# First feed-forward layer: squares of the late group earlier, another first block product, state rows after the high halves, and the own layer's operand by chunks

**Profile.** One profiled execution on the slowest core, in us unless ns is written; L12 is line 12 of the kernel. 1 busy time (PEld: TensorE's weight loads), 2 busy tenths in 40 slices (PEclk: granted clock), 3 DMA queues, 4 the chain that ended last, 5 costly groups with the idle time before them and its releaser, 6 DMA issues. The chain is left out here.

```text
span 1500.7 us, 22258 instructions; the slowest of 8 cores (1488.5 to 1500.7 us)
## 1 busy us (share of the span) xinstructions
PE 1422.0 (95%) x8956; PEld 1358.7 (91%) x8956; DVE 768.4 (51%) x1207; ACT 462.2 (31%) x775; POOL 532.5 (35%) x328
## 2 busy tenths in 40 slices
PE   5999999899889999999999999999999888998998
PEld 5999998899879999999999999999998775568998
DVE  5598996407687454535445453554546454303112
ACT  6344424524444132131322223132232333221101
POOL 4569951613335243342434325253343411000000
PEclk8999999999877889999999999999999999999999
DMA  6111120210231111211112111111260049019891
GB/s 189 46 40 43 42 68 4 76 40 1 71 113 43 43 48 38 71 57 43 43 43 71 43 43 57 43 43 43 71 180 17 1 128 306 10 39 298 272 295 39
DMA packets 123426, 118.59 MB, mean 79 GB/s; under 512 B 7032, under 2 KB 113365, under 8 KB 122813
## 3 DMA queue, kind: packets, MB, share of 16 engines
q1 hardware_dynamic: 122749, 107.71, 23.8%
q0 software_dynamic: 432, 5.24, 1.0%
q10 hardware_dynamic: 144, 4.21, 0.8%
HBM read 110.95 MB, written 6.20 MB: 78 GB/s over the span
## 5 line engine op out<-in xcount | busy, mean ns | idle before, releaser
L1705 POOL TENSOR_TENSOR weight_sum<-w_raw,weight_sum 128x512 fp32r<-128x512 f32 x80 | 106.0, 1326 | 314.3 <-ACT weight_sum L1592 314.3
L63 PE MATMUL proj<-operand_hi,w_hi 128*128 128x340 f32 (+1 forms) x480 | 155.7, 324 | 4.3 <-POOL operand_lo L738 4.3
L64 PE MATMUL proj<-operand_lo,w_hi 128*128 128x340 f32 (+1 forms) x480 | 154.6, 322 | 0.0
L65 PE MATMUL proj<-operand_hi,w_lo 128*128 128x340 f32 (+1 forms) x480 | 154.5, 322 | 0.0
L329 POOL TENSOR_TENSOR w_lo<-w_raw,w_hi 128x1024 fp32r<-128x1024 f32 x42 | 107.5, 2561 | 69.0 <-ACT w_hi L324 69.0
L1705 POOL TENSOR_TENSOR w_lo<-w_raw,w_hi 128x512 fp32r<-128x512 f32 x80 | 104.9, 1317 | 68.7 <-ACT w_hi L1592 68.7
L816 DVE SCALAR_TENSOR_TENSOR tap_sum<-a_prompt,taps,tap_sum 128x1024 f32<-128x1024 f32 x89 | 114.8, 1290 | 3.1
L1438 PE MATMUL gate_bank<-operand_hi,w_lo 128*128 128x348 f32 (+1 forms) x320 | 103.6, 324 | 0.0
L1437 PE MATMUL gate_bank<-operand_lo,w_hi 128*128 128x348 f32 (+1 forms) x320 | 103.5, 323 | 0.0
L1436 PE MATMUL gate_bank<-operand_hi,w_hi 128*128 128x348 f32 (+1 forms) x320 | 103.5, 323 | 0.0
L1881 DVE TENSOR_TENSOR summed<-summed,down_bank 128x340 f32<-128x340 f32 (+1 forms) x152 | 76.0, 506 | 47.1 <-PE down_bank L65 47.1
(11 more groups left out here) (508 smaller groups left out, 4006.1 us busy)
## 6 DMA issues: line engine op xcount, KB each, us to landing
w_raw<-in_w_ffn_gate SPq DMA_DIRECT2D x22, 512.0 KB, 4.7
w_raw<-in_w_ffn_up SPq DMA_DIRECT2D x22, 512.0 KB, 4.3
w_raw<-in_w_ffn_down SPq DMA_DIRECT2D x22, 512.0 KB, 4.9
w_gate<-in_w_ffn_gate SPq DMA_DIRECT2D x11, 1024.0 KB, 8.3
w_up<-in_w_ffn_up SPq DMA_DIRECT2D x11, 1024.0 KB, 12.0
w_down<-in_w_ffn_down SPq DMA_DIRECT2D x11, 1024.0 KB, 13.9
w_raw<-in_w_in_conv SPq DMA_DIRECT2D x20, 512.0 KB, 4.0
residual_spill<-residual ACTq DMA_DIRECT2D x1, 4112.0 KB, 14.1
```

The source lines that it names most:

```text
L63: pe.matmul(out, w_hi(k), x_hi(k), start=(k == 0), stop=False)
L64: pe.matmul(out, w_hi(k), x_lo(k), start=False, stop=False)
L65: mm = pe.matmul(out, w_lo(k), x_hi(k), start=False, stop=(k == chunks - 1))
L1705: pool.tensor_tensor(lo, raw_part(part, f), hi.bitcast(F32), ALU.subtract).then_inc(part_lo, 1)
```

**Old kernel.**

- time, median of 3 runs: 1495.55 us (1495.42 to 1495.81)
- the profiled execution: its own time: 1502.52 us
- span of its slowest core (core 5), and of the 8 cores: 1500.7 us; 1488.5 to 1500.7 us
- mean granted TensorE clock, core 5; the others: 0.961; 0.969 to 0.982
- busy on core 5: TensorE, VectorE, ScalarE, GpSimd: 95%, 51%, 31%, 35%
- output projection, first feed-forward products, own layer (core 5): about 284 to 383, 383 to 466, 1342 us to the end

**Computes.**

```python
def rmsnorm(x, g):
    y = x * rsqrt(mean(x * x, axis=-1) + 1e-6)
    return y * g

def swiglu_ffn(h, wg, wu, wd):
    return (silu(h @ wg) * (h @ wu)) @ wd

for layer in range(2):
    hp = rmsnorm(yp, mix_pre_gain[layer])
    op = conv_mixer(hp, ...) if layer == 0 else latent_attention(hp, ...)   # conv also returns its last rows as new state
    yp = yp + rmsnorm(op, mix_post_gain[layer])
    fp = swiglu_ffn(rmsnorm(yp, ffn_pre_gain[layer]), w_ffn_gate[layer], w_ffn_up[layer], w_ffn_down[layer])
    yp = yp + rmsnorm(fp, ffn_post_gain[layer])
# the same for 32 sample rows (4 for each core); D_MODEL 1024, 1024 prompt rows, D_FF 2816, all float32
```

**Modification.** In the output projection ScalarE turns the state rows after the high halves of groups 1 and 2, no longer between them, and the sum of squares of group 0's feed-forward norm comes a tile later. In the feed-forward stage ScalarE squares the late group ahead of the first SiLU, and VectorE folds these squares inside group 1's norm, between the reciprocal and the scaling; the sum and the root follow earlier, GpSimd's share of a norm is 2 chunks of 8 in place of 3, the first block by half-size products begins with P1, and a multiplication moves ahead of two weight sums. In the own layer the feed-forward operand is built chunk by chunk as gain * residual (ready early) plus gain * scaled output, the residual itself is added afterwards, and the sum of squares is formed after the up product.

```diff
@@ out_stage
-                for u in {13: [0], 17: [1], 20: [2]}.get(n, []):
+                for u in {13: [0], 18: [1], 20: [2]}.get(n, []):
                     norm.sum(pe, u)
...
             for g in range(1, GROUPS):
                 for a, b in ((0, POOL), (POOL, DC)):
                     act.copy(c.hi[:, a:b, c.groups[g]], c.acc[:, a:b, c.groups[g]]).then_inc(hi_set, 1)
-                if g == 1:
-                    for j, (_, _, width) in enumerate(STATES):
-                        act.wait_ge(turned, j + 1)
-                        act.copy(rows[j], ring[BANKS - 1 - j][0:width, 0:CHAN]).then_inc(turned_kept, 1)
+            for j, (_, _, width) in enumerate(STATES):
+                act.wait_ge(turned, j + 1)
+                act.copy(rows[j], ring[BANKS - 1 - j][0:width, 0:CHAN]).then_inc(turned_kept, 1)
...
-UNIT_AT_START = ("G2U", "G2G", "P1", "P6", "P5", "P7", "P4", "P2", "P3")
+UNIT_AT_START = ("P1", "G2U", "G2G", "P6", "P5", "P7", "P4", "P2", "P3")
@@ ffn_stage
+        norm.POOL_SHARE = 2
...
                 if (f, g) == (0, 0):
                     norm.sum(pe, 0)
+                if (f, g) == (1, 0):
+                    norm.sum(pe, 1)
                 if (f, g) == (0, LATE_GROUP):
                     norm.sum(pe, 2)
                 up(f, g)
-                if (f, g) == (1, 0):
-                    norm.sum(pe, 1)
...
             norm.root(act, 0)
+            norm.square(act, 1)
             silu(0, 0)
-            norm.square(act, 1)
             split(0, 0)
             norm.high(act, 0)
+            norm.root(act, 1)
             silu(1, 0)
             split(1, 0)
-            norm.root(act, 1)
             silu(0, 1)
...
             norm.fold(dve, 0)
-            norm.scale(dve, 0, lambda: multiply(0, 0))
-            norm.fold(dve, 1)
+            norm.scale(dve, 0, lambda: (norm.fold(dve, 1), multiply(0, 0)))
+            low(0, 0)
             norm.share(dve, 0, 1)
-            low(0, 0)
-            multiply(1, 0)
+            norm.scale(dve, 1, lambda: multiply(1, 0))
             low(1, 0)
-            norm.scale(dve, 1)
             norm.share(dve, 1, 1)
...
             scale_gate(1)
+            sum_weights("S1", FIRST_UNIT)
             scale_silu(1)
-            for part in ("S1", "S3", "S2"):
+            multiply(1, LATE_GROUP)
+            for part in ("S3", "S2"):
                 sum_weights(part, FIRST_UNIT)
-            multiply(1, LATE_GROUP)
@@ own_layer_stage
+        operand = sb("own_operand", [P, DC, N])
+        pre_gain = [c.param[:, ROW_FFN_PRE + DC + m:ROW_FFN_PRE + DC + m + 1] for m in range(DC)]
...
-                    if (f, name) == (0, "gate") and k % HALF == 0:
-                        pe.wait_ge(gained, k // HALF + 1)
-                    mm = pe.matmul(bank[f % 2][:, 0:N], w[s][:, k, j * P:(j + 1) * P], c.acc[:, k, :], start=(k == 0), stop=(k == DC - 1))
+                    if (f, name) == (0, "gate"):
+                        pe.wait_ge(gained, k + 1)
+                    mm = pe.matmul(bank[f % 2][:, 0:N], w[s][:, k, j * P:(j + 1) * P], operand[:, k, :], start=(k == 0), stop=(k == DC - 1))
...
                 half(f, "gate", w_gate, gate_bank, gate_scaled, gate_done)
+                half(f, "up", w_up, up_bank, hidden_set, up_done)
                 if f == 0:
...
                     mm.then_inc(squares_summed, 1)
-                half(f, "up", w_up, up_bank, hidden_set, up_done)
...
+            for m in range(DC):
+                ins = dve.tensor_scalar(operand[:, m, :], c.y[:, m, :], pre_gain[m], None, ALU.mult)
+            ins.then_inc(residual_gained, 1)
             for b in range(BANKS):
                 gain_chunks(b, post_gain, mix_squared, mix_gained)
...
             for h in range(2):
                 part = slice(h * HALF, (h + 1) * HALF)
-                gain = c.param[:, ROW_FFN_PRE + DC + h * HALF:ROW_FFN_PRE + DC + (h + 1) * HALF].unsqueeze(2).to_broadcast([P, HALF, N])
                 dve.tensor_tensor(c.acc[:, part, :], c.acc[:, part, :], across, ALU.mult).then_inc(mix_scaled, 1)
                 dve.wait_ge(mix_scaled, h + 1)
+                for m in range(h * HALF, (h + 1) * HALF):
+                    dve.scalar_tensor_tensor(out=operand[:, m, :], in0=c.acc[:, m, :], scalar=pre_gain[m], in1=operand[:, m, :],
+                                             op0=ALU.mult, op1=ALU.add).then_inc(gained, 1)
+            for h in range(2):
+                part = slice(h * HALF, (h + 1) * HALF)
                 dve.tensor_tensor(c.y[:, part, :], c.y[:, part, :], c.acc[:, part, :], ALU.add).then_inc(mix_added, 1)
-                dve.wait_ge(mix_added, h + 1)
-                dve.tensor_tensor(c.acc[:, part, :], c.y[:, part, :], gain, ALU.mult).then_inc(gained, 1)
```

More of the change, by code:

```diff
@@ L2689, in own_layer_stage @@
         hidden = [sb(f"own_hidden{s}", [P, N]) for s in range(2)]
-        rows, squares = sb("out_rows", [P, 2, D]), sb("own_norm_squares", [P, DC, N])
+        rows, squares, operand = sb("out_rows", [P, 2, D]), sb("own_norm_squares", [P, DC, N]), sb("own_operand", [P, DC, N])
         rstd, out_rstd, primer = sb("own_norm_rows", [P, N])[:], sb("out_norm_columns", [P, 2]), sb("root_primer", [P, 2])
@@ L2713, in own_layer_stage @@
         tiles = [("y_prompt", 0, OWN), ("y_sample", OWN, SAMPLE)]
+        pre_gain = [c.param[:, ROW_FFN_PRE + DC + m:ROW_FFN_PRE + DC + m + 1] for m in range(DC)]
+        residual_gained = sem("own_residual_gained")
         post_gain, out_gain = ([c.param[:, row + DC + m:row + DC + m + 1] for m in range(DC)] for row in (ROW_MIX_POST, ROW_FFN_POST))
@@ L2884, in _ @@
             dve.wait_ge(mix_gained, BANKS)
+            dve.wait_ge(residual_gained, 1)
             across = rstd.unsqueeze(1).to_broadcast([P, HALF, N])
```

**Estimate beforehand.** TensorE was taken to bound the kernel, with the change acting on its idle time; 0.6 + 3.7 + 2.0 = 6.3 us less gave 1489.2 us, 8 times in 10 between 1485.5 and 1492.8.

**Effect.** The changed kernel takes 1489.64 us (median of 7 runs) against 1495.81 us for the kernel before, measured beside it (7 runs). The kernel is faster by 0.46% by the ratio, and by 6.2 us by the two medians.

The account below looks back on a forecast made before the run.

Parts of the forecast that it names:

- the first term: Output projection: waits of 4.5 us go, but the sum whose norm ends the stage comes only 0.6 us sooner; 0.6 us counted.
- the second: First feed-forward stage, late group: waits of 4.0 and 5.1 us together give about 3.7 us, not 9.
- the third: Own layer: first gate product starts on chunk 0; about 2.0 us of the 3.8 us wait and the pause between halves go.
- What ends the stage: Output projection: group 1's norm and GpSimd's residual share end it, the share 1.3 us behind TensorE's last tile.
- a new wait of some 3 us: First feed-forward stage, ahead of P4: TensorE waits for VectorE's join, which moves only with the late group's chain.
- the wait for the late group's low half: First feed-forward stage: this 4.0 us wait all but vanishes, as scaling ends about 2.8 us sooner and GpSimd's share is shorter.
- The way to the other side: From 470 us: clock of 0.84 kept 60 us longer loses 10 us, time about 1499 us; chance of slower overall 0.05.

**Why the prediction was right in its sum and wrong in its terms.**

The changed kernel took 6.2 us less (ratio 0.9954, interval 0.9943 to 0.9965) and the forecast was 6.3 us less. That sum was right, and the terms behind it were not. 0.6, 3.7 and 2.0 us were forecast for the output projection, the first feed-forward stage and the own layer. With one of the three parts alone on the kernel before, the mean span of the cores over 9 or 10 executions was 1.7, 1.8 and 1.9 us shorter, each good to 0.5 to 0.8 us; the stretches of the two profiled executions, by the median core, gave 2.1, 2.7 and 1.4 us. So the first term was about a third of what came, the second about twice, and the third right within its error; that the first two misses, 1.1 us too little and 1.9 us too much, nearly cancelled was luck. The parts alone add up to 5.4 of the 6.2 us, which agree within the error. The main cause of the outcome is that TensorE's waits in these three stages shrank, and with two of them, the 2.5 us wait of the output projection and the 3.8 us wait of the own layer, stretches of half clock that had followed them went or got shorter; each of the three parts gives its share, none of them most of it.

**Output projection, forecast 0.6 us, measured 2.1 us in its stretch and 1.7 us in the span.** The step said that taking the state rows out of ScalarE's way removes a wait of 2.5 us, that the sum of squares placed one tile later hides 2 us more, and that the sum whose norm ends the stage nevertheless comes only some 0.6 us sooner. It came 3.3 us sooner by the medians of the cores (92.0 to 88.6 us into the stage). The wait had been priced at its length, and it cost more: from the stage's first product to the first sum of squares it is 4.2 us less (60.1 to 55.9), not 2.5, since behind the 2.45 us wait the granted clock was 0.53 for 3.6 us, 1.2 GHz of 2.4, and 13 products ran where 25 run in the changed kernel. By the Trainium skill, page "TensorE: Matmul & The Clock Gate", section "Part 1: The HAM clock gate", an idle array falls to 1.2 GHz and gets 2.4 GHz back after sustained activity; these rows agree. The norm that ends the stage started its reciprocal 2.7 us sooner by the medians (95.1 to 92.4 us into the stage). What ends the stage was right for the kernel before, where GpSimd's residual share ended 0.2 to 1.4 us behind TensorE's last product, and no longer for the changed one: there TensorE's last product ends 0.2 to 0.3 us behind the share on every core. TensorE now waits 3.8 us ahead of the third sum of squares, where it did not wait before, and the sum and the products right behind it run at a clock of 0.53 to 0.62 over 3.6 us. With this part alone on the kernel before, all eight cores showed 104.4 to 104.5 us for the stage against 106.2 to 107.7.

**First feed-forward stage, forecast 3.7 us, measured 2.7 us in its stretch between one pair of executions, and 1.8 us in the span with this part alone.** P4 is the fourth of the seven half-size products of the first joined block. That VectorE's join ahead of it sets when it starts, and that a new wait of some 3 us would appear there, was right: it appeared, 3.1 to 4.7 us long, and P4 started at the same time whether P1, the first of the seven, came first or third. Three things were missed.
- A share of the residual over two chunks in place of three was to take GpSimd 2.8 us in place of 4.21. It took 4.14 us. Core 1 after, the shares of VectorE and of GpSimd (start, duration):

```profile
411.38 2.32 DVE L239 TENSOR_TENSOR residual<-residual,summed 128x2088 f32<-128x2088 f32 x1
411.12 4.14 POOL L239 TENSOR_TENSOR residual<-residual,summed 128x696 f32<-128x696 f32 x1 [9.17 <-DVE summed L212]
```

  GpSimd ends 1.56 us behind VectorE's own share; with three chunks it had ended 2.28 us behind it. That is 2.2 us for each 1000 of its columns both times (696 and 1044), as if it began only when VectorE ended, and VectorE's share grew from 1.97 to 2.32 us by the chunk that it was given. So GpSimd ended 1.3 us later than forecast, and the wait for the late group's low half, which was to vanish, stayed at 2.6 us; no run shows how much of it is this. The Trainium skill, page "SBUF — State Buffer", section "SBUF: two separate sides", has VectorE and GpSimd lock a shared port pair for a whole instruction, the other standing still; the two durations agree with it. The page gives the lock to the one that starts first; here GpSimd's row starts 0.26 us ahead (the times of GpSimd's rows are rough) and VectorE's took no longer for it, so in this point the measurement decides.
- The squares placed ahead of the first SiLU (2.61 us on ScalarE) hold up that SiLU, and TensorE waits for it ahead of the gate product of block 1: 1.6 to 3.4 us on the eight cores of the changed kernel, against at most 1.6 us before. With the late group's whole norm put back as it was in the changed kernel, the stage took 2.1 us more and the span 1.7 us more: that is what the earlier norm is worth.
- P1 ahead of the late group's products was counted as filling a gap for nothing lost. With the old order and everything else kept, the stage took 89.5 us against 91.8 up to the first down product, and the span was 1.0 us shorter (good to 0.8). P1 shortens the wait ahead of the late group, where the slow clock that followed was paid out of slack, and lengthens the one ahead of P4, behind which TensorE sets the pace. Behind P4 the clock was 0.56 and 13 products ran in 3.5 us; with the old order it was 1.00 and 20 ran. Part of the 2.3 us is given back at once: with the old order TensorE then waits 0.6 to 0.7 us for VectorE, and 200 products behind the first down product 0.1 to 1.6 us of the gain are left.

In the single executions with this stage's code untouched it took 94.5, 92.2 and 92.6 us, so the 2.7 us of one pair are partly the execution that was profiled; the mean span over 10 executions with this part alone, 1.8 us shorter (good to 0.7), is the better size, and it excludes the forecast 3.7.

**Own layer, forecast 2.0 us, measured 1.4 us in its stretch, 1.5 us with this part alone, and 1.9 us in the span with it alone.** The operand by chunks does start the first gate product 1.1 us sooner behind the reciprocal (1.26 us after its end in place of 2.37). But the wait is still 2.7 us long, and on seven of eight cores the clock falls behind it as before. What runs in the slow stretch has changed: before, it was the gate product, 3.85 us for 16 instructions; on the same core it is now the gate's second half (2.13 us for 8 instructions in place of 1.29) and part of the up product (2.61 us for 16 in place of 1.96). With the wait filled by products that nobody reads, gate, up and sum ran at full clock and the stretch lost a further 1.4 us, down to 29.18 or 29.19 us on every core; the one core whose clock stayed at 1.00 behind the unfilled wait had 29.18 us too. The filling ahead of P4 took 2.2 us off the feed-forward stage. This is the direct evidence that the slow clock, and not the operands, held those products.

**The way to the other side,** a granted clock near 0.84 kept for 60 us longer by a fuller TensorE, did not show: in the changed kernel's profiled execution no core had that stretch, and its means were 0.979 to 0.990 against 0.961 to 0.982. That is one execution of each; what brings such a stretch on stays open.

**What to carry to other kernels.**

Price a TensorE wait like the ones here (2.45 to 4.7 us) as its length plus the 1.3 to 2.7 us that half clock cost behind them, and ask for each wait who pays that second part: nobody where the engine will wait again soon, the kernel where the engine sets the pace from there on. So look before moving work from ahead of one wait to ahead of another: here a long wait ahead of slack cost less than a long one ahead of dense work. When an elementwise operation on two tensors is divided between VectorE and GpSimd and both start together, as here, add their times instead of taking the longer one. And read a small gain over several executions: with its code untouched one stage differed by 2.3 us between three of them.

**What the runs showed of the hardware beyond what was expected.**

- Adding 14 and 11 dummy products to two waits made the stretches around them 2.2 and 1.4 us shorter; the own layer's stretch then took 29.18 or 29.19 us on every core, where it had spread from 29.2 to 30.8.
- A wait of 1.4 us left the clock at 1.00 over the 3.5 us that followed, one of 3.15 us brought it to 0.56 there, and one of 2.45 us to 0.53 over 3.6 us. Waits of one length did not all end alike: behind a wait of 2.1 us ahead of the late group's up product the clock fell on five cores of the changed kernel (0.54 to 0.71 over 3.5 us) and stayed at 1.00 on three, and behind the own layer's 2.70 us wait it fell on 27 of 32 cores in four kernels.
- GpSimd took 4.14 us for a sum over 696 columns and 4.21 us for one over 1044, each begun beside a VectorE sum on other chunks of the same tensors.
